# Gates computed inside the projection stage, router logits inside the transposes, and a shorter end of the expert stage

## What was changed

1. The gates stage is gone as a stage. Its steps are put, one group behind each of eight v tiles (tiles 18 to 25, written out instead of looped), into the projection stage, on TensorE, ScalarE and VectorE; `gc` and `beta` share a tile, so that 9 transposes do for both.
2. In the route stage the router's columns stand beside an identity: one ordinary matmul per frame tile and block of 128 features gives 128 columns of transposed frames and 8 columns of partial logits, which VectorE adds up. ScalarE copies rows in three pieces per tile, with three row buffers for the stores. The gate values (softmax) are computed last on VectorE. The comparison for the first expert's token numbers, the matmuls behind it and the gathers go in three pieces. Matmuls without use keep TensorE busy in three places (2, 7 and 6 calls of 2 instructions).
3. In the expert stage every engine reads the job count first, one branch encloses the loop over the additional jobs, and the rows of the last ranked job are stored by SyncE instead of GpSimd.

```diff
-    gates_stage(nc, m, hT, io)
     project_stage(nc, m, hT, io)
...
 # project_stage, TensorE
-                with pe.Fori(NQK // 2 + 1, ZT - 1) as i:
+                def gates_0():
+                    pe.wait_ge(gw_split, PRE + 1)
+                    pe.wait_ge(rooted, PRE + 6 * (NQK // 2))
+                    gate_logits(0)
+                    gate_logits(1)
+                def gates_1():
+                    pe.wait_ge(gate_copied, PRE + 1)
+                    gate_logits(2)
+                def gates_2():
+                    pe.wait_ge(gate_copied, PRE + 3)
+                    for t, (s, n) in enumerate(TILES):
+                        last = pe.transpose(pba[0:n, t, :, :]..., chan[:, s:s + n], cst(C_ID)[0:2 * HV, 0:2 * HV])
+                def gates_4():
+                    pe.wait_ge(gv, PRE + 6)
+                    pe.matmul(pgc, cst(C_INCL), g, start=True, stop=True).then_inc(cum, 1)
+                def gates_5():
+                    pe.wait_ge(gv, PRE + 7)
+                    pe.matmul(pgl, cst(C_LAST), gc, start=True, stop=True).then_inc(cum, 1)
+                    ...
+                def gates_6():
+                    pe.wait_ge(gv, PRE + 8)
+                    turn_rows(0)
+                    pe.wait_ge(last_ready, PRE + 1)
+                    turn_rows(1)
+                def gates_7():
+                    pe.wait_ge(rows_copied, PRE + 1)
+                    turn_rows(2)
+                for n, gates in enumerate((gates_0, gates_1, gates_2, None, gates_4, gates_5, gates_6, gates_7)):
+                    product(GATES + n // 2, n % 2)
+                    if gates:
+                        gates()
+                with pe.Fori(GATES + 4, ZT - 1) as i:
...
 # project_stage, ScalarE: gates_0, gates_2, gates_5 behind silu of the same tiles (Exp, Exp, Ln; Exp, Exp, Exp)
 # project_stage, VectorE: gates_0 to gates_7 behind the convolution of the same tiles
+                for n, gates in enumerate((gates_0, gates_1, gates_2, gates_3, gates_4, gates_5, gates_6, gates_7)):
+                    conv(GATES + n // 2, n % 2)
+                    gates()
...
 # route_stage, TensorE
+                keep_busy(pe, m, ph[:, 0, 0, :], 2)
                 for t, (s, n) in enumerate(TILES):
-                    for k in range(KD):
-                        last = pe.matmul(pl[0:n, t, :], xT[:, k, s:s + n], wr[:, k, :], start=(k == 0), stop=(k == KD - 1))
-                last.then_inc(proj, 1)
-                for t, (s, n) in enumerate(TILES):
-                    for h in range(2):
-                        ...
-                        for k in range(4):
-                            last = pe.transpose(ph[0:n, i % 4, k, :], xT[:, 4 * h + k, s:s + n], m["const"][:, 0:P])
+                    for b, ks in enumerate(K_GROUPS):
+                        if t >= 2:
+                            pe.wait_ge(part_taken, PRE + fills(t - 2, b) + 1)
+                        for g, k in enumerate(ks):
+                            last = pe.matmul(ph[0:n, t % 2, b, TURN * g:TURN * (g + 1)], xT[:, k, s:s + n], turn[:, k, :], start=True, stop=True)
                         last.then_inc(turned, 1)
...
+                keep_busy(pe, m, ph[:, 0, 0, :], 7)
                 for i, (c, rows) in enumerate(job_tiles(FIRST_CAP)):
+                    pe.wait_ge(chosen_ready, PRE + i + 1)
                     for t, (s, n) in enumerate(TILES):
-                        last = pe.matmul(pid[0:rows, i:i + 1], chosen[0:n, t, c:c + rows], idsf[0:n, t:t + 1], ...)
-                last.then_inc(ids_summed, 1)
+                        last = pe.matmul(pid(i, rows), chosen[i][0:n, t, :], idsf[0:n, t:t + 1], ...)
+                    last.then_inc(ids_summed, 1)
+                keep_busy(pe, m, ph[:, 0, 0, :], 6)
...
 # expert_stage
         def jobs(eng, job):
+            n_jobs = eng.value_load(r["jobs"][0:1, JOBS:JOBS + 1], min_val=NE, max_val=JOBS)
             for j in range(NE):
                 job(j)
-            n_jobs = eng.value_load(r["jobs"][0:1, JOBS:JOBS + 1], min_val=NE, max_val=JOBS)
-            with eng.Fori(NE, JOBS) as j:
-                with eng.If(j < n_jobs):
-                    job(j)
+            with eng.If(n_jobs > NE):
+                with eng.Fori(NE, JOBS) as j:
+                    with eng.If(j < n_jobs):
+                        job(j)
...
+                def leave_last():
+                    sp.wait_ge(yr_copied, PRE + YFILLS * NE)
+                    for i, (s, n) in enumerate(job_tiles(caps(NE - 1))):
+                        sp.dma_start(m["y_dram"][bass.ds(base(NE - 1) + s, n), :], yrow[0:n, i, :]).then_inc(last_stored, 16)
+                    sp.wait_ge(last_stored, PRE + 16 * XT)
+                    sp.sem_inc(y_left, 1)
...
 # expert_stage, GpSimd
                     if j:
                         leave(j - 1)
-                    if j == NE - 1:
-                        leave(j)
```

More of the change, by code:

```diff
@@ L373, in _ @@
                         frames(t + 2)
[L376 to L411, removed]
-                for k in range(KD):
[L413 to L416, removed]
-                for t, (s, n) in enumerate(TILES):
-                    last = pe.transpose(pba[0:n, t, :, :].rearrange("p a h -> p (a h)"), chan[:, s:s + n], cst(C_ID)[0:2 * HV, 0:2 * HV])
-                last.then_inc(proj, 1)
[L420 to L488, removed]
@@ L521, in project_stage @@
         pn = st.ps("pn", [P, 2, 512])
+        wba, wba_hi, wba_lo = (st.sb(n, [P, KD, 2 * HV]) for n in ("wba", "wba_hi", "wba_lo"))
+        gb, ea = st.sb("gb", [P, NT, 2, HV]), st.sb("ea", [P, HV])
+        gc, beta = gb[:, :, 0, :], gb[:, :, 1, :]
+        spare, spare2 = kq[:, :, :, :].rearrange("p h x t -> p (h x t)"), gbh[:, :, :, :].rearrange("p a h t -> p (a h t)")
+        part = lambda at, n: spare[:, TOK + at:TOK + at + n]
+        chan, tok_rows = spare[0:2 * HV, 0:TOK], spare2[0:2 * HV, 0:TOK]
+        ba = part(0, 2 * NT * HV).rearrange("p (t a h) -> p t a h", a=2, h=HV)
+        xa, t0, t1, g = (part((2 + n) * NT * HV, NT * HV).rearrange("p (t h) -> p t h", h=HV) for n in range(4))
+        tcols = spare2[:, TOK:TOK + NT * HV * N_COL].rearrange("p (t hp i c) -> p t hp i c", hp=2, i=HK, c=N_COL)
+        by_token = lambda bank, at, n=1: pn[:, bank, at:at + n * NT * HV]
+        pba = by_token(1, 0, 2).rearrange("p (t a h) -> p t a h", a=2, h=HV)
+        pgc, pgl = (by_token(b, 0).rearrange("p (t h) -> p t h", h=HV) for b in range(2))
+        pend = by_token(0, NT * HV, 2).rearrange("p (half t h) -> p half t h", half=2, h=HV)
+        halves = lambda x: x.rearrange("p t (i hp) -> p t hp i", hp=2)
+        cst = lambda n: m["const"][:, n * P:(n + 1) * P]
+        gw_loaded, gw_rounded, gw_split, gate_channels, gate_copied, gate_turned, gv, gown, ga = (st.sem(n) for n in (
+            "gates_w_loaded", "gates_w_rounded", "gates_w_split", "gate_channels", "gate_channels_copied", "gate_tokens", "gates_vector", "gates_own", "gates_scalar"))
+        cum, ended, last_ready, rows_turned, rows_copied, columns, spread, rows_stored = (st.sem(n) for n in (
+            "cumulated", "ends_spread", "last_decays", "rows_turned", "rows_copied", "columns_ready", "columns_spread", "rows_stored"))
         two = lambda n: [st.sem(f"{n}{u}") for u in range(2)]
@@ L586, in store_solved, with store_gates @@
                         sp.dma_start(m["solved_dram"][way, :, bass.ds(n, 1), :].rearrange("p o f -> p (o f)"), src.rearrange("p r c -> p (r c)")).then_inc(solved_stored, 16)
+                def store_gates():
+                    sp.wait_ge(columns, PRE + 1)
+                    for hp in range(2):
+                        for half in range(2):
+                            to = m["cols"][CHUNK * hp:CHUNK * hp + CHUNK, :, :, :].rearrange("p (t two) i c -> p t two (i c)", two=2)[:, :, half, :]
+                            sp.dma_start(to, tcols[CHUNK * half:CHUNK * half + CHUNK, :, hp, :, :].rearrange("p t i c -> p t (i c)")).then_inc(spread, 16)
+                    sp.wait_ge(rows_copied, PRE + 3)
+                    sp.dma_start(m["rows_dram"].rearrange("a h t -> (a h) t"), tok_rows).then_inc(rows_stored, 16)
+                    sp.wait_ge(spread, PRE + 64)
+                    sp.wait_ge(rows_stored, PRE + 16)
+                sp.dma_start(wba[:, :, :], io["gdn_w_in"][0][:, CONV_CH + V_DIM:].rearrange("(k p) c -> p k c", p=P)).then_inc(gw_loaded, 16)
                 with sp.Fori(0, NQK // 2) as i:
@@ L592, in _ @@
                     sp.wait_ge(stored[u], PRE + 16 * (NQK // 2))
+                with sp.Fori(NQK // 2, GATES + 4) as i:
+                    for u in range(2):
+                        store(i, u, silued)
+                store_gates()
                 load(NT - 1, SAMPLE, 0)
-                with sp.Fori(NQK // 2, ZT - 1) as i:
+                with sp.Fori(GATES + 4, ZT - 1) as i:
                     for u in range(2):
@@ L653, in _, with gate_logits, turn_rows @@
                 product(NQK // 2, 1, (NQK // 2 - 1, 1))
```

(133 more changed lines are left out.)

93 lines of the change are left out of this document (46 added, 47 removed).

## The program it belongs to

```python
def _gdn_layer(x, ...):
    h = _rmsnorm(x, norm_g)
    proj = h @ w_in
    qkv, z, b, a = jnp.split(proj, [CONV_CH, CONV_CH + V_DIM, CONV_CH + V_DIM + HV], axis=-1)
    ...                                   # q, k, v: causal convolution of 4 taps, silu, l2 norm of q and k
    beta = jax.nn.sigmoid(b)
    g = -jnp.exp(a_log) * jax.nn.softplus(a + dt_bias)
    ...                                   # gated delta rule over chunks of 64 with cumsum(g) and beta

def _moe_ffn(x, g, router, w1, w3, w2):
    h = _rmsnorm(x, g).reshape(-1, D)
    logits = (h @ router).astype(jnp.float32)
    top_v, top_i = lax.top_k(logits, TOP_K)
    gates = jax.nn.softmax(top_v, axis=-1)
    ...                                   # tokens sorted by expert; per expert (silu(xs @ w1) * (xs @ w3)) @ w2
    out = jax.ops.segment_sum(y, tok, num_segments=n)
    return x + out
```

## The kernel as it stood

| | us |
|---|---|
| time before, median of 3 | 4518.84 |
| the profiled execution's own time | 4524.06 |
| its span | 4522.5 |
| TensorE busy (matmul) | 4216.5, 93% |
| VectorE, ScalarE, GpSimd busy | 2106.3, 1614.2, 898.1 |
| first instruction of the gates stage | 45.11 |
| first instruction of the projection stage | 85.15 |
| first instruction of the route stage | 2663.58 |
| first instruction of the expert stage | 2751.21 |
| first weight matmul of the expert stage | 2765.13 |
| last transpose copy of the expert stage ends | 4439.67 |
| first instruction of the final stage | 4458.53 |

### Profiler output for the unedited kernel

How to read it: one execution, slowest core, us unless ns; L and a number is a source line. 1 busy time by engine, 2 the same in 40 slices (tenths; PEclk the granted TensorE clock), 3 DMA queues, 4 the chain that set the end, 5 groups by cost and what they waited for, 6 DMA issues and landing times. The chain is left out here.

```text
span 4522.5 us, 84835 instructions
## 1 busy us (share of the span) xinstructions
PE 4216.5 (93%) x33666; PEld 4034.7 (89%) x33666; DVE 2106.3 (47%) x2822; ACT 1614.2 (36%) x2845; POOL 898.1 (20%) x657
## 2 busy tenths in 40 slices
PE   6999998998999999899888887999999999999992
PEld 4999997887989999899875786999999999999992
DVE  3555565765441111343336534444454545545554
ACT  3772332555210000221115323534343444444441
POOL 0334211442433323243211222000000000000001
PEclk8999999999999999999989987999999999999996
DMA  2223587665432222342200125556565666666675
GB/s 72 72 86 101 147 220 197 154 163 164 138 87 88 81 87 78 122 134 81 52 20 0 39 74 128 159 153 170 165 176 168 178 176 188 175 182 193 181 207 185
DMA packets 999020, 592.68 MB, mean 131 GB/s; under 512 B 114961, under 2 KB 957298, under 8 KB 998818
## 3 DMA queue, kind: packets, MB, share of 16 engines
q1 hardware_dynamic: 923824, 510.20, 40.7%
q10 hardware_dynamic: 65970, 52.44, 3.9%
q0 software_dynamic: 9024, 27.24, 1.9%
HBM read 493.67 MB, written 95.72 MB: 130 GB/s over the span
## 5 line engine op out<-in xcount | busy, mean ns | idle before, releaser
L2578 DVE TENSOR_TENSOR experts_w<-experts_raw,experts_w 128x1024 fp32r<-128x1024 f32 x352 | 415.4, 1222 | 139.1 <-ACT experts_w L2542 139.1
L210 PE MATMUL experts_pa<-experts_hx,experts_w 128*128 128x264 f32 (+6 forms) x1408 | 411.7, 292 | 2.9 <-DVE experts_w L2578 2.9
L210 PE MATMUL experts_pd<-experts_hid,experts_w 128*128 128x264 f32 (+6 forms) x1408 | 410.0, 291 | 0.0
L212 PE MATMUL experts_pa<-experts_hx,experts_w 128*128 128x264 f32 (+6 forms) x1408 | 409.0, 290 | 0.0
L211 PE MATMUL experts_pa<-experts_hx,experts_w 128*128 128x264 f32 (+6 forms) x1408 | 408.7, 290 | 0.0
L210 PE MATMUL experts_pb<-experts_hx,experts_w 128*128 128x264 f32 (+6 forms) x1408 | 408.7, 290 | 0.0
L211 PE MATMUL experts_pd<-experts_hid,experts_w 128*128 128x264 f32 (+6 forms) x1408 | 408.4, 290 | 0.0
L212 PE MATMUL experts_pd<-experts_hid,experts_w 128*128 128x264 f32 (+6 forms) x1408 | 408.1, 290 | 0.0
L212 PE MATMUL experts_pb<-experts_hx,experts_w 128*128 128x264 f32 (+6 forms) x1408 | 408.0, 290 | 0.0
L211 PE MATMUL experts_pb<-experts_hx,experts_w 128*128 128x264 f32 (+6 forms) x1408 | 407.6, 289 | 0.0
L210 PE MATMUL proj_pm<-hT,proj_w_hi 128*128 128x384 f32 (+1 forms) x1152 | 388.2, 337 | 0.0
(11 more groups left out here) (440 smaller groups left out, 10661.3 us busy)
## 6 DMA issues: line engine op xcount, KB each, us to landing
experts_raw<-in_moe_w SPq DMA_DIRECT2D x352, 512.0 KB, 4.7
experts_raw<-in_moe_w SPq DMA_DIRECT2D x128, 704.0 KB, 5.9
projected<-proj_out SPq DMA_DIRECT2D x48, 544.0 KB, 4.0
proj_w<-in_gdn_w_in ACTq DMA_DIRECT2D x48, 512.0 KB, 4.1
ffnup_w<-in_ffn_w SPq DMA_DIRECT2D x44, 512.0 KB, 5.0
ffndown_w<-in_ffn_w SPq DMA_DIRECT2D x32, 704.0 KB, 4.8
mixout_w<-in_gdn_w_out SPq DMA_DIRECT2D x32, 512.0 KB, 3.9
hidden<-ffnup_hid ACTq DMA_DIRECT2D x22, 544.0 KB, 2.8
```

The lines of the kernel that those rows point to most:

```text
L210: pe.matmul(out, as_r(w_hi), as_r(x_hi), start=first, stop=False)
L212: return pe.matmul(out, as_r(w_lo), as_r(x_hi), start=False, stop=last)
L2578: dve.tensor_tensor(as_r(w[:, u, 1, x, 0:KD, :]), raw[:, x, u, 0:KD, :], w[:, u, 0, x, 0:KD, :], ALU.subtract).then_inc(split[x][u], 1)
```

## Forecast, written ahead of the run

Where the change acts, a serial chain and not the amount of matmul work was taken to set the time, so savings add: 23 + 24 + 9 = 56 us, from 4518.8 to 4463 us, range 4449 to 4477.

## Measured

The edit saved 1.4% of the run time.

The changed kernel took 4457.1 us, the median of four runs (4453.78 to 4463.48); the kernel before, over its four runs, 4521.61 us (4516.87 to 4525.02). The ratio is 0.986 with a 95% interval of 0.9843 to 0.9877: 64.5 us less by the medians. The forecast was 4463 us with a range of 4449 to 4477.

A forecast was written before the change was run, and what follows sets the result against it.

The forecast's parts named there:

- Gates: Gates stage before the projection: its 40 us go, 12 for logits, 4 for transposes and small products, 1 of waits stay; 23 us back.
- the way that was feared to end slower: Projection's v tiles: gate chain out of step with convolutions, TensorE waits 8 us at seven steps, about 4530 us; slower: 0.02.
- Route: Route stage: 20 us from merged matmuls reaching the chain in full, about 4 from token numbers in three pieces; 24 us.
- The first term: Route stage up to ranking: merged matmuls take about 23 us instead of 44 for router matmuls and transposes; 20 us back.
- the price of the merged matmuls: Route stage: eight transposes take 1.23 us, so 144 merged instructions of 136 columns take about 23 us.
- The exponential: Route stage: VectorE waited 16.53 us for it; moved to the end, ranking starts about 6 us after the last merged matmul.
- What follows the rank chain's start: Route stage, later part: taking the token numbers in three pieces gives about 4 us more.
- Experts: Expert stage's end: of GpSimd's 17.67 us, 6 for stores, 2 for barrier; skipping the loop saves 10, less 1: 9 us.

## Review

### Why the prediction was right, and where its steps missed

The forecast said that three serial chains get shorter and that their gains add: 23 us for the gates, 24 for routing, 9 at the end of the experts, 56 in all, from 4518.8 to 4463 us. Measured were 4457.1 us, 64.5 less. The main cause is that serial work came off the path between the big matmul stages: on cuts at instructions that both kernels have, the three changed stretches became 24.2, 29.9 and 10.8 us shorter, 64.9 together, while TensorE's total busy time fell by 10 us only. The stretches are the start of the program to the first score matmul of the projection stage, the route stage's first instruction to the experts' first weight matmul, and the experts' last row copies to the final stage. Each part alone, put into the kernel before, gave its own stretch and left the others: the gates 23.6 us (the kernel took 4500.7 us, ratio 0.9946), the route stage 30.1 us (4490.55 us, ratio 0.9928), the expert stage 10.5 us at its end (4508.81 us, ratio 0.9965).

**Gates: right, nearly to the microsecond.** The step was: 40 us of a stage that overlaps nothing go, 12 us of logits and 4 of small products are paid in full on TensorE, 1 us is waited. The first product of the projection came 38.8 us earlier (55.1 against 93.9) and the stretch from it to the first scores became 14.6 us longer (416.8 against 402.2), nearly all of it work for the gates: the gate logits took 11.9 us, the small products 2.5, and TensorE waited 0.3 us, ahead of the first product and not in the v tiles. 24.2 us remain. The 14.48 us from which the 12 were taken is VectorE's wait; the logits themselves ran at the half clock until 53.8, 5.4 of their 14.5 us. That the gate steps would fall out of step with the convolutions, the way that was feared to end slower, did not occur. The code puts each group of steps behind the tile after the one whose results it needs; that this is the reason was not tested.

**Route: the mechanism was right, the size too small, 24 against 29.9 us.** The sum had 20 us up to the start of the rank chain (the steps on VectorE that rank the tokens by expert), and 4 for what follows. Measured were 23.0 (53.4 us became 30.4) and 7.0. The first term was mis-sized by the price of the merged matmuls: it took 0.154 us for an instruction from a burst of eight transposes (1.23 us), and so 23 us for 144. In that burst the starts lie 0.137 us apart, two short waits included, and the last transpose alone lasts 0.27 us. Back to back, the 144 instructions took 17.95 us, 0.125 each. Of these 5 us the stage gives 3.6 back, as the merged matmuls begin 6.2 us after its first instruction where the logits began 2.6 us after it; 2.4 us of that are filling matmuls ahead of them (matmuls without use that keep TensorE busy), which the sum had left out. The 6 us put between the last merged matmul and the rank chain were 6.3. With only the merging undone the stretch to the experts' first weight matmul was 88.1 us instead of 71.6: 16.5 of the 29.9 us are the merging's.

Why merging pays so much is seen in the weight loads. These are the rows of one line, in the kernel with separate logits and then in the changed one (duration in ns, smallest, median, largest):

```profile
L2244 PEld LDWEIGHTS route_lengths<-route_turn,xT x144: 182/333/333, 2639.3 to 2668.9; 128*128 128x128 f32 x128, 128*64 128x64 f32 x16
```

```profile
L2244 PEld LDWEIGHTS route_ph<-route_turn,xT x144: 133/190/338, 2648.6 to 2667.0; 128*128 128x128 f32 x128, 128*64 128x64 f32 x16
```

A matmul with 8 columns needs the same load of 128x128 float32 weights as one with 136. With 8 columns TensorE was granted 0.50 of the clock for all 29.1 us, its 1.2 GHz level, and a load took 333 ns; with 136 columns the clock was 0.94 and the median load 190 ns, and the nine loads at the low clock took 337 ns. The separate form is 144 instructions for the logits, 0.213 us apart at the low clock, and 72 for the transposes (one for a transpose, where a float32 matmul takes two); the merged form is 144 instructions in all, 0.116 us apart once the clock is high. The Trainium skill ("TensorE: Matmul & The Clock Gate", LDWEIGHTS) says that a load's time goes by the weights' columns; the loads of the 8-column matmuls agree with that, 333 ns for 128 columns of weights and 227 ns for the 64 of the last frame tile.

**The exponential: a step that failed.** The step was: VectorE waits 16.53 us for the exponential, the gate values that need it are computed last, and only so does the gain of the matmuls reach the rank chain in full. With the gate values put back into the middle of VectorE's chain, and the merged matmuls kept, the same stretch stayed at 71.6 us. The wait was one for the last row copy, behind which the exponential stood in ScalarE's queue. In the kernel before:

```profile
2713.14 1.26 ACT L2201 ACTIVATE route_hrow<-route_ph,frame_rinv 64x512 f32<-64x512 f32 x2 [1.54 <-DMA h_rows<-route_hrow]
2714.41 1.28 ACT L2203 ACT_TABLE_LOAD   x1
2715.71 0.21 ACT L2203 ACTIVATE route_e<-route_m 128x9 f32<-128x9 f32 x1
```

Once the copies end with the merged matmuls, the exponential is ready 1.5 us before the ranks are. The order counts only beside separate logits: with the merging undone and the gate values last, the exponential ended at 2684.5, 3.3 us after the rank chain had started at 2681.3, so there the move is worth about 3 us, an estimate from these two rows.

**What follows the rank chain's start: 4 put, 7.0 measured.** I put 4 us on taking the token numbers in three pieces. From the rank chain's start to the last token numbers it was 23.2 us before and 20.6 after, so 2.6. More came later: from the last token numbers to the first weight matmul it was 24.9 us and is 20.6. Two of the three gathers now start before the last numbers are there, so GpSimd's DRAIN, the instruction that closes its part of the stage, ends 4.7 us after the last numbers; before, it ended 9.1 us after them and was what the stage waited for last. And the experts' filling matmuls run at the full clock (3.67 us against 6.60). The full clock is bought with filling matmuls in the route stage, which now end last there, 3.1 us after GpSimd's DRAIN, and cost more than they give: without any of them the stretch was 69.7 us instead of 71.6. On the whole kernel that doesn't show, 4458.96 us against 4457.1.

**Experts: the number right, the account of it half right.** The step was: of the 17.67 us that GpSimd stands idle at the end, 6 are for the stores to land and 2 for the barrier, and reading the count first and skipping the loop saves the other 10, less 1 for the earlier read. The end became 10.8 us shorter and the read cost at most 0.5. But only 4.1 us were the count and the loop; the trace of the kernel before shows them on GpSimd behind the last landing, and behind them GpSimd's DRAIN of 6.9 us. With SyncE storing the last rows and the loop put back, the end was 12.0 us: 4.2 us for the count and the loop, and a DRAIN of 0.007 us. With the branch as well it was 8.8 us. So the branch is worth 3.8 us and the store's move 6.9 us, and the sum's 9 came near 10.8 by luck: it had the loop at more than twice its length and no DRAIN. The store itself is not faster: 5.8 us from the first issue to the last landing on GpSimd, 5.5 and 6.2 on SyncE. GpSimd still has a DRAIN as long (6.7 us), but at 4232.7, some 160 us before the stage ends.

### What to carry to other kernels

Look for stages in which the big engine is idle or at its low clock, and price them by the whole stretch from their first instruction to the next stage's first: that is what moving them among other work gives back, less the work itself. A matmul with few columns cost a full weight load here (333 ns with 8 columns, 337 with 136, both at the low clock), so columns that share the stationary operand with another pass over it belong in that pass. Before a wait is credited to the instruction that it names, see what stood ahead of that instruction in its queue; and at the end of a stage see which engine waits last and what it still has to run after its wait, its closing DRAIN included, before you price the wait.

### What the runs showed of the hardware

- TensorE was busy without a gap and still at its 1.2 GHz level in two places. The router's 8-column matmuls, with only the merging undone, filled 29.1 of 29.1 us at a granted 0.50. The 1-column matmuls of the changed kernel, which find the token numbers, ran at 0.54, though fourteen 512-column ones had run until 2.5 us before them and the clock stood at 1.00 in between. The rows are these stretches of the changed kernel: fills, pause, 1-column matmuls. The columns are the busy time of TensorE, its loads, VectorE, ScalarE and GpSimd, then the granted clock, the DMA share and GB/s.

```profile
2673.40:2682.30 8.90, 8.86 (x15) 3.50 (x14) 7.27 (x40) 0.00 (x0) 0.00 (x0) 0.70 0.00 0
2682.30:2684.70 2.40, 0.00 (x0) 0.00 (x0) 2.25 (x6) 0.00 (x0) 0.00 (x0) 1.00 0.01 3
2684.70:2694.10 9.40, 9.38 (x54) 9.30 (x54) 2.48 (x6) 0.00 (x0) 1.96 (x2) 0.54 0.19 56
```

- Float32 transposes of 128 columns did get the high clock: 0.82 over the 11.6 us of them in the kernel with only the merging undone, directly after 29.1 us at 0.50, and TensorE ran nothing but transposes while the clock rose. The Trainium skill ("TensorE: Matmul & The Clock Gate", Part 4: PE-mode transpose) says that the full clock does not engage for transposes; this measurement differs, and decides here.
- A loop of seven passes whose bodies are all skipped took 3.5 us on SyncE, 0.5 us a pass, and the read of the count ahead of it 0.6 us; on GpSimd, in the kernel before, the loop took 3.2 us. The Trainium skill ("Advanced Engine Details and Errata", Control Flow Timing) gives about 108 ns for a compare and branch. A pass here holds two of them, so by that figure they would be 0.22 of the 0.5 us, an estimate; the profile shows 45 ns as the duration of one, and the measurement decides.
- The DRAIN with which GpSimd closes the expert stage lasted 6.92 us in the kernel before, where it began 4.1 us after GpSimd's last store had landed, and 6.68 us in the changed kernel, where it began 0.3 us after. SyncE's lasted 0.007 us in the changed kernel, 0.3 us after the last store had landed. What GpSimd's DRAIN waits for is open.
